# A two-layer encoder on one core: the last two steps of each block solve done for both directions together, and the next head group's inverse put elsewhere in VectorE's order

## The chip, the cores and the metric

The kernel runs on one core of a Trainium2 chip. The metric is the time of one execution in microseconds (us), median of several runs. The engines are called PE (TensorE), DVE (VectorE), ACT (ScalarE), POOL (GpSimd) and SP (SyncE, which here issues most DMAs). All data is float32. Every matmul of the program appears in the trace as two matmul instructions and two weight loads, so 16 matmuls of the code are "x32" in a row of the trace.

## The reference, cut to what matters

Two layers on 256 tokens of width 1024: dilated attention and a dense SwiGLU, then bidirectional RWKV-7 time mixing and a top-2-of-8 expert SwiGLU. The change lies in the time mixing, whose recurrence is

```
def wkv_scan(r, w, k, v, a, b, reverse):
    def step(state, inp):
        r_t, w_t, k_t, v_t, a_t, b_t = inp
        sa = jnp.einsum('bhvk,bhk->bhv', state, a_t)
        state = state * w_t[:, :, None, :] + sa[..., None] * b_t[:, :, None, :] + v_t[..., None] * k_t[:, :, None, :]
        return state, jnp.einsum('bhvk,bhk->bhv', state, r_t)
...
y_f = wkv_scan(rf, decay[0], k_dir[0], vf, -kk, kk * a[0], reverse=False)
y_b = wkv_scan(rf, decay[1], k_dir[1], vf, -kk, kk * a[1], reverse=True)
y = y_f + y_b
```

with 16 heads of 64 channels, once forward and once backward over the tokens.

## The kernel before, in words

The recurrence is computed in chunks of 128 tokens. Within a chunk the step-by-step update becomes a triangular system of 128 unknowns for each head. The heads are taken in four groups of four, `q` = 0 to 3 (`NQ` = 4); each engine has a function `head_turn(q)`, called once for each group, and executes its instructions in the order in which that function writes them. In a turn the two chunks are solved one after the other for each direction `d` (0 forward, 1 backward): the early solve (`late` = 0; first chunk of its direction), then the state, then the late solve (`late` = 1). In the same turn the inputs of the next group (`nq`) are made.

A system is solved in two parts. The 16x16 blocks on its diagonal are inverted on DVE (`inverse_rows`, `inverse_low`, `inverse_cross`, `inverse_out`), one block on each of 128 partitions. They get there by DMA: SP writes the blocks to DRAM (`xd`), reads them back as lanes (semaphore `lane_in`, two DMAs from `xd`), waits for `inv_ok`, writes the inverses out (`td`, line 742) and scatters them with eight DMAs (line 750) into `GT`, for which the next turn's PE waits (`gt_in`). What stands outside the diagonal is then done by a series of products on PE: `E` and its square `E2`, and a chain of values z0 to z5. `z1` and `z4` are copied from PSUM to SBUF by ACT, `z2`, `z3` and `z5` are added up by DVE (lines 2663 and 2670). `need(s, late, d)` is PE's wait for a value of direction `d`. Each step is made by `four(...)`, for four heads of one direction: with `by_halves` (line 847) every 128x64 product is split into two of 64 output columns on the two column halves `COLS` of the array, which alternate; z5 needs only 64 rows of output, so it is made with `run` (line 839) on one column half.

For z3, z4 and z5 the code goes over the two directions, so that the product of one direction stands beside the evacuation of the other. After the early z5, PE has transposes for the next group (lines 1262 and 1263, `operands`), and only then adds z5 to y (`early_y`, line 1303); in the last group it goes to `early_y` at once. Between the late steps PE has `state_y(0)` and `state_y(1)` (line 1303). After the late z5 comes its add to y, and then `later_pairings(nq)`: `pairings(nq, 1)`, `values` of sets 0 and 2, `pairings(nq, 3)`, `values` of sets 1 and 3. `pairings(nq, 3)` waits for `br.sb`, which DVE raises in `pairings_out(nq, 1)` (line 2605). On DVE the late part of the turn is

```
pairings_out(nq, 0)
pairings_out(nq, 2)
chain_step(z2, 27, 1)
inverse_rows(nq, 1, 4)
chain_step(z3, 30, 1)
inverse_rows(nq, 4, HB)
inverse_low()
chain_step(z5, 34, 1)
inverse_cross()
inverse_out(nq)
pairings_out(nq, 1)
```

with HB = 8; `inverse_rows(nq, 1, ...)` begins with the wait for `lane_in` and a copy (line 2623), then two small instructions for each row (lines 2627 and 2629). `inverse_low` and `inverse_cross` are two instructions each (lines 2635 and 2637).

After the four turns come the output projection, the router, and the eight experts, whose weights (167 DMAs of 2048 KB, named `mw`) stream in while PE works.

Of the kernel before, what the change touches and what calls it, by code (L numbers as in the profile page):

```python
# [22 lines left out]
P = 128  # L23
# [16 lines left out]
RH = 64  # L40
# [3 lines left out]
COLS = (slice(0, RH), slice(RH, P))  # L44
# [113 lines left out]
def build(nc, x_in, xp_in, pos_in, const_in, mask_in, vec_in, rows_in, qk_rows, qk_cols, wqkv, awo, wrkv, w0, w1, w2, a0, a1, a2,  # L158
          g1, g2, bwo, fw13, fw2, router, mw13, mw2, out):
    ctx = ExitStack()  # L160
    with ctx:
        arena = ctx.enter_context(nc.sbuf_tensor("arena", [P, WORDS], F32))
        ps = ctx.enter_context(nc.psum_tensor("ps", [P, 8, 512], F32))
# [182 lines left out]
        E2Tm = [m.take(4, P) for _ in range(2)]  # L346
# [27 lines left out]
        ze = [[lent.take(4, RH) for _ in range(2)] for _ in range(2)]  # L374
        lent = Region(0, SLOT)
        zl = [[lent.take(4, RH) for _ in range(2)] for _ in range(2)]
# [456 lines left out]
        def _(pe):  # L833
            mm = pe.matmul
# [170 lines left out]
            for hg in range(HG):  # L1005
# [142 lines left out]
                for j in range(8):  # L1148
                    h, t, c = j // 2, j % 2, hg * 8 + j
# [180 lines left out]
            def chain_of(q, late):  # L1330


                turn = [17 * late]

                def four(done, of, by, width=P, rows=slice(0, P)):

                    bank = 5 + turn[0] % 3
                    turn[0] += 1
                    for h in range(4):
                        o = ps[rows, bank, h * width:(h + 1) * width]  # L1340
                        product = by_halves if width == RH and rows == slice(0, P) else run
                        last = product(o, [(of[:, h, rows], by[:, h, :])])
                    last.then_inc(done.ps, 1)

                return four, turn

            def gt_of(d, late):
                t = 1 - d if late else d
# [1 line left out]

            def head_turn(q):
                nq = q + 1 if q + 1 < NQ else None
                four, _ = chain_of(q, 0)

                def need(s, late, d):
                    pe.wait_ge(s.sb, chain(q, late, d))
# [35 lines left out]
                for d in range(2):  # L1392
                    need(z2, 0, d)
                    four(z3, E2Tm[d], ze[d][1], RH)
                for d in range(2):
                    need(z3, 0, d)
                    four(z4, E2Tm[d], ze[d][0], RH)
                late_rows = (slice(RH, P), slice(0, RH))
                for d in range(2):
                    need(z4, 0, d)  # L1400
                    four(z5, E2Tm[d], ze[d][1], RH, late_rows[d])

                def early_y():

# [41 lines left out]
                    early_y()  # L1446
                    state()

                four, turn = chain_of(q, 1)
                mo = mo_late[q % 2]  # L1450
                four(ET, mo[0], gt_of(0, 1))
                four(E, gt_of(0, 1), mo[0])
# [34 lines left out]
                    four(z3, E2Tm[d], zl[d][1], RH)  # L1487
                state_y(0)
                pe.wait_ge(gate_sb, q + 1)
                for d in range(2):  # L1490
                    need(z3, 1, d)
                    four(z4, E2Tm[d], zl[d][0], RH)
                state_y(1)
                for d in range(2):
                    need(z4, 1, d)
                    four(z5, E2Tm[d], zl[d][1], RH, late_rows[d])
                for d in range(2):
                    need(z5, 1, d)
                    for h in range(4):
# [658 lines left out]
        def _(dve):  # L2158
# [480 lines left out]
            def inverse_low():  # L2639

                times(cross, lin[:, HB:BLK, 0:HB], inv_l[:, 0:HB, 0:HB])

            def inverse_cross():

                times(inv_l[:, HB:BLK, 0:HB], inv_l[:, HB:BLK, HB:BLK], cross)
# [8 lines left out]
            def head_turn(q):  # L2654
                nq = q + 1 if q + 1 < NQ else None

                def bank(n):
                    return ps[:, 5 + n % 3, :]

                def step(s, n, late, d, dst, src):  # L2660

                    dve.wait_ge(s.ps, chain(q, late, d))
                    dve.tensor_tensor(dst.rearrange("p a b -> p (a b)"), bank(n)[:, 0:RQ], src.rearrange("p a b -> p (a b)"), ALU.add).then_inc(s.sb, 1)  # L2663

                def step_u(n, late, d, a):

                    r = (slice(RH, P), slice(0, RH))[d]
                    a = a.rearrange("p a b -> p (a b)")[r]
                    dve.wait_ge(z5.ps, chain(q, late, d))
                    dve.tensor_tensor(a, ps[r, 5 + n % 3, 0:RQ], a, ALU.add).then_inc(z5.sb, 1)  # L2670

                def chain_step(s, n, late):
                    for d in range(2):
                        z = zl[d] if late else ze[d]
                        if s is z2:
                            dve.wait_ge(z1.sb, chain(q, late, d))
                            step(s, n + d, late, d, z[1], z[0])
                        elif s is z3:
                            dve.wait_ge(z2.sb, chain(q, late, d))
                            step(s, n + d, late, d, z[0], z[1])  # L2680
                        else:
                            dve.wait_ge(z3.sb, chain(q, late, d))
                            step_u(n + d, late, d, z[0])

                if nq:
                    keys(nq, 0)
                    keys(nq, 1)
                    scaled_a(nq, 0)
                    scaled_b(nq, 0)
                chain_step(z2, 8, 0)  # L2690
                if nq:
                    scaled_a(nq, 1)
                chain_step(z3, 10, 0)
                if nq:
                    scaled_b(nq, 1)
                chain_step(z5, 14, 0)
                if nq:
                    to_end(nq, 0)
                    to_end(nq, 1)
                dve.wait_ge(St.ps, q + 1)  # L2700
                for d in range(2):
                    for f in range(2):
                        r = slice(f * RH, f * RH + RH)
                        dve.tensor_tensor(S0[d][r, f::2, :], ps[r, 5 + 16 % 3, 2 * d * RH:2 * (d + 1) * RH].rearrange("p (a n) -> p a n", a=2),
                                          pm[q % 2][d][r].unsqueeze(2).broadcast_to([RH, 2, RH]), ALU.mult).then_inc(St.sb, 1)
                if nq:
                    off_blocks(nq, 0)
                    off_blocks(nq, 1)
                dve.wait_ge(z0.sb, 4 * (q + 1))
                for d in range(2):  # L2710
                    z = z0l[d].rearrange("p a b -> p (a b)")
                    dve.wait_ge(KS.ps, 2 * q + d + 1)
                    dve.tensor_tensor(z, bank(19 + d)[:, 0:RQ], z, ALU.add).then_inc(KS.sb, 1)
                if nq:
                    off_blocks(nq, 2)
                    off_blocks(nq, 3)
                    pairings_out(nq, 0)
                    pairings_out(nq, 2)
                chain_step(z2, 27, 1)
                if nq:  # L2720
                    inverse_rows(nq, 1, 4)
                chain_step(z3, 30, 1)
                if nq:
                    inverse_rows(nq, 4, HB)
                    inverse_low()
                chain_step(z5, 34, 1)
                if nq:
                    inverse_cross()
                    inverse_out(nq)
                    pairings_out(nq, 1)  # L2730
                    pairings_out(nq, 3)
# [487 lines left out]
```

## Time and profile before

| | |
|---|---|
| median of 3 runs | 1739.38 us (1739.1 to 1740.3) |
| profiled execution | 1740.53 us, span 1738.6 us |
| PE busy | 1681.5 us (97%) |
| DVE, ACT, POOL busy | 837.4, 336.4, 219.5 us |
| recurrence (four turns) | from about 654 us to about 869 us of the span |
| experts | from about 908 us to the end |

Times in rows are us from the start of the span. In a timeline row the first number is the start and the second the duration of a merged piece; "[2.16 <-DVE ...]" is the idle time of the engine before the piece and who ended it. A matmul's own duration, some 0.22 us, overlaps its neighbours; the rate is seen in the distance from the start of a piece to the start of the next.

### The profile page before, as it was taken

How to read it: one execution, taken by the hardware profiler on the slowest of the kernel's cores; microseconds unless marked ns; L12 is line 12 of the kernel's file. 1: busy time of each engine (PE TensorE's matmuls, PEld its weight loads, DVE VectorE, ACT ScalarE, POOL GpSimd, SP SyncE). 2: the span in 40 equal slices, each digit the busy share in tenths (PEclk: the TensorE clock that was granted, in tenths of full speed). 3: DMA queues.
4: the chain of work that ended last, by engine and by line, in shares of the span. 5: the costliest groups of instructions: out<-in, count | busy, mean ns of one | idle time of the engine just before them, and what ended most of it. 6: DMA issues, size and time to landing. Idle time of an engine off the chain costs nothing.

```text
span 1738.6 us, 31939 instructions
## 1 busy us (share of the span) xinstructions
PE 1681.5 (97%) x13592; PEld 1107.6 (64%) x13592; DVE 837.4 (48%) x1889; ACT 336.4 (19%) x721; POOL 219.5 (13%) x301
## 2 busy tenths in 40 slices
PE   8999998999998999899899999999999999999997
PEld 6888886688644558788856555555555555555553
DVE  6656653555658446867334333443333333333332
ACT  3334323122102315434320000000001000010100
POOL 2431340000001413642300000000000000000000
PEclk9999999999999999999989999999999999999999
DMA  8542427453642011100686999999999999999996
GB/s 322 200 154 89 167 76 242 153 186 148 209 145 97 28 28 23 32 15 17 250 325 258 383 385 427 427 426 426 427 427 426 427 427 426 427 427 426 427 427 263
DMA packets 111553, 460.47 MB, mean 265 GB/s; under 512 B 28064, under 2 KB 57008, under 8 KB 89776
## 3 DMA queue, kind: packets, MB, share of 16 engines
q1 hardware_dynamic: 109360, 457.60, 66.3%
q8 instruction: 110, 1.80, 0.4%
q10 hardware_dynamic: 2048, 0.78, 0.2%
q14 instruction: 35, 0.29, 0.1%
HBM read 456.26 MB, written 2.10 MB: 264 GB/s over the span
## 4 chain that ended last, share of the span: by engine, by line
PE 87%; DMA 5%; DVE 4%; ACT 2%; issue 1%; SPq 0%; POOL 0%; DVEq 0%
PE ps L1650 20%; PE ps L839 15%; PE ps L1021 12%; PE ps L893 10%; PE ps L1623 10%; PE ps L1660 6%; DMA arena<-mw 4%; PE ps L1630 3%; PE ps L847 2%; PE ps L1189 2%; PE ps L885 1%; PE ps L1547 1%; PE ps L913 1%; PE ps L1035 1%; PE ps L1303 1%
## 5 line engine op out<-in xcount | busy, mean ns | idle before, releaser
L1650 PE MATMUL ps<-arena 128*64 128x256 f32 x3584 | 397.7, 380 | 5.9 <-DMA arena<-mw 5.9
L1650 PEld LDWEIGHTS ps<-arena 128*64 128x64 f32 x3584 | 256.7, 137 | 159.8 <-issue 30.1
L839 PE MATMUL ps<-arena 128*128 128x128 f32 (+12 forms) x1914 | 305.4, 330 | 9.6 <-DVE arena L2837 2.3
L2967 DVE TENSOR_TENSOR arena<-arena,ps 64x256 f32<-64x256 f32 x140 | 59.5, 425 | 460.0 <-ACT arena L2136 459.9
L839 PEld LDWEIGHTS ps<-arena 128*128 128x128 f32 (+4 forms) x1914 | 221.5, 188 | 77.7 <-issue 57.9
L1021 PE MATMUL ps<-arena 128*128 128x256 f32 x952 | 210.7, 379 | 0.1
L1623 PE MATMUL ps<-arena 128*64 128x512 f32 x896 | 203.0, 597 | 3.7 <-DMA arena<-mw 1.9
L1021 PEld LDWEIGHTS ps<-arena 128*128 128x128 f32 x952 | 178.5, 190 | 23.8 <-issue 0.5
L893 PE MATMUL ps<-arena 128*128 128x256 f32 (+1 forms) x714 | 189.0, 425 | 0.0
L2136 ACT ACTIVATE arena<-ps 64x256 f32<-64x256 f32 x140 | 52.8, 377 | 681.3 <-PE ps L1650 590.7
L893 PEld LDWEIGHTS ps<-arena 128*128 128x128 f32 x714 | 134.8, 190 | 50.6 <-issue 34.4
L1623 PEld LDWEIGHTS ps<-arena 128*64 128x64 f32 x896 | 60.4, 136 | 124.9 <-issue 119.9
L2945 DVE STREAM_TRANSPOSE arena<-arena 32x128 f32<-32x128 f32 x448 | 136.3, 304 | 7.3
L1660 PE MATMUL ps<-arena 128*32 128x256 f32 x1792 | 102.5, 381 | 0.0
L2368 DVE TENSOR_TENSOR arena<-arena 128x1024 f32<-128x1024 f32 (+3 forms) x92 | 86.0, 959 | 22.0 <-PE ps L893 20.9
L1660 PEld LDWEIGHTS ps<-arena 128*32 128x32 f32 x1792 | 55.4, 110 | 44.4 <-issue 10.8
L847 PE MATMUL ps<-arena 128*64 128x64 f32 x1408 | 55.0, 232 | 7.3 <-DVE arena L2663 5.4
L847 PEld LDWEIGHTS ps<-arena 128*64 128x64 f32 x1408 | 48.2, 144 | 18.5 <-issue 13.4
L2956 DVE STREAM_TRANSPOSE arena<-arena 32x64 f32<-32x64 f32 x224 | 53.3, 238 | 3.6
L1630 PE MATMUL ps<-arena 128*32 128x256 f32 x896 | 54.1, 382 | 0.0
L2027 ACT ACTIVATE arena<-ps 128x512 f32<-128x512 f32 (+1 forms) x80 | 40.4, 517 | 52.0 <-PE ps L839 25.6
L1630 PEld LDWEIGHTS ps<-arena 128*32 128x32 f32 x896 | 26.6, 109 | 26.2 <-issue 10.7
(288 smaller groups left out, 1374.0 us busy)
## 6 DMA issues: line engine op xcount, KB each, us to landing
arena<-mw SPq DMA_DIRECT2D x167, 2048.0 KB, 27.0
arena<-wqkv SPq DMA_DIRECT2D x35, 1024.0 KB, 7.4
arena<-fw SPq DMA_DIRECT2D x32, 1024.0 KB, 7.4
arena<-wrkv SPq DMA_DIRECT2D x12, 1024.0 KB, 7.3
arena<-awo SPq DMA_DIRECT2D x4, 1024.0 KB, 6.3
arena<-bwo SPq DMA_DIRECT2D x4, 1024.0 KB, 9.2
arena<-mw SPq DMA_DIRECT2D x2, 1024.0 KB, 38.6
arena<-rows SPq DMA_DIRECT2D x4, 384.0 KB, 4.6
```

Of the source, the lines that this page charges most:

```text
L839: last = mm(o, a, b, start=(n == 0), stop=(n == len(pairs) - 1))
L847: last = mm(o[c], a[:, c], b, start=(n == 0), stop=(n == len(pairs) - 1))
L893: last = mm(ps[:, bank, 0:b.shape[2]], a[:, k, :], b[:, k, :], start=(start and k == 0), stop=(stop and k == n - 1), skip_group_check=True)
L1021: last = mm(ps[:, bank, 0:256], a[:, k, :], b[:, k, :], start=(start and k == 0), stop=(stop and k == 3), skip_group_check=True)
L1623: last = mm(ps[r, 5, :], hidT[:, g % 2, k, 0:64], w[:, k, a * 512:(a + 1) * 512], start=(first and k == 0), stop=(end and k == 3), skip_gr ...
L1630: last = mm(ps[r, 6, 0:256], hidT[:, g % 2, k, 64:CAP], w[:, k, a * 256:(a + 1) * 256], start=(first and k == 0), stop=(end and k == 3), s ...
L1650: last = mm(ps[r, g % 4, 0:256], picked[:, b, k, 0:64], w[:, k, a * 256:(a + 1) * 256], start=(k == 0), stop=(k == KB - 1))
L1660: last = mm(ps[r, (7, 4)[p % 2], 0:256], picked[:, b, k, 64:CAP], pair[a % 2][:, k, a // 2 * 256:a // 2 * 256 + 256], start=(k == 0), stop ...
L2368: dve.tensor_tensor(out, a, b, op).then_inc(sums_ok, 1)
L2945: last = dve.transpose(o[:, :, :, 32 * i:32 * i + 32], src[:, :, :, j, :])
L2956: last = dve.transpose(o[:, a, :, 64:CAP], src[:, :, j, :])
L2967: dve.tensor_tensor(hid_e[RH:P, p % 2, i, :], sg_e[RH:P, j % 2, :], ps[RH:P, bank, 0:256], ALU.mult).then_inc(hide_sb, 1)
```

## The change

The z4 and z5 products of both directions are put into one loop each, and PE waits once, for direction 1's value, ahead of each. z4 uses only the 64 contraction rows that its result needs (`r = COLS[d]`), so that each matmul takes 64 rows and 64 columns, a quarter of the array, and four following ones take the four quarters. z5 keeps 128 rows and alternates the two column halves, one for each direction. The semaphore is raised for both directions at the end of the loop. On DVE the parts of the next group's inverse are spread otherwise over the late solve.

```
+                def z4_of_both(z):
+                    banks = [5 + (turn[0] + d) % 3 for d in range(2)]
+                    turn[0] += 2
+                    for h in range(4):
+                        for a in range(2):
+                            for d in range(2):
+                                r, c = COLS[d], COLS[(a + d) % 2]
+                                last = mm(ps[c, banks[d], h * RH:(h + 1) * RH], E2Tm[d][r, h, c], z[d][0][r, h, :], start=True, stop=True)
+                                if h == 3 and a == 1:
+                                    last.then_inc(z4.ps, 1)
+                def z5_of_both(z):
...
+                    for h in range(4):
+                        for d in range(2):
+                            r = (slice(RH, P), slice(0, RH))[d]
+                            last = mm(ps[r, banks[d], h * RH:(h + 1) * RH], E2Tm[d][:, h, r], z[d][1][:, h, :], start=True, stop=True)
+                            if h == 3:
+                                last.then_inc(z5.ps, 1)
...
-                for d in range(2):
-                    need(z3, 0, d)
-                    four(z4, E2Tm[d], ze[d][0], RH)
-                late_rows = (slice(RH, P), slice(0, RH))
-                for d in range(2):
-                    need(z4, 0, d)
-                    four(z5, E2Tm[d], ze[d][1], RH, late_rows[d])
+                need(z3, 0, 1)
+                z4_of_both(ze)
+                need(z4, 0, 1)
+                z5_of_both(ze)
...
                     pairings_out(nq, 0)
+                    inverse_rows(nq, 1, 4)
                     pairings_out(nq, 2)
                 chain_step(z2, 27, 1)
                 if nq:
-                    inverse_rows(nq, 1, 4)
+                    inverse_rows(nq, 4, 6)
                 chain_step(z3, 30, 1)
                 if nq:
-                    inverse_rows(nq, 4, HB)
-                    inverse_low()
+                    inverse_rows(nq, 6, HB)
                 chain_step(z5, 34, 1)
                 if nq:
+                    inverse_low()
                     inverse_cross()
                     inverse_out(nq)
```

The late solve on PE is changed in the same way as the early one, with `state_y(1)` still between z4 and z5.

On PE, in the late solve of a turn, the order is (L847: z3 and before the change z4; L839 64x64: z5 before; L1353 and L1364: the new z4 and z5; L1303: adds to y):

```order
-L847 MATMUL ps<-arena 64x64 x16
-L1303 MATMUL ps<-arena 64x64 x8
-L839 MATMUL ps<-arena 64x64 x8
+L1353 MATMUL ps<-arena 64x64 x16
+L1303 MATMUL ps<-arena 64x64 x8
+L1364 MATMUL ps<-arena 64x64 x8
 L1303 MATMUL ps<-arena 64x64 x16
```

The counts are unchanged; z4 and z5 now are single loops over both directions.

On DVE before, from `pairings_out(nq, 2)` (the first three rows) through the z2 step (L2663), three rows of the inverse, and the z3 step:

```order
L2605 TENSOR_TENSOR arena<-ps,arena 128x512
L2607 TENSOR_TENSOR arena<-ps,arena 128x512
L2608 TENSOR_TENSOR arena<-ps,arena 128x512
L2663 TENSOR_TENSOR arena<-ps,arena 128x256 x2
L2623 COPY arena<-arena 64x256
L2627 TENSOR_TENSOR arena<-arena 128x2
L2629 TENSOR_REDUCE arena<-arena 128x2
L2627 TENSOR_TENSOR arena<-arena 128x8
L2629 TENSOR_REDUCE arena<-arena 128x2x2
L2627 TENSOR_TENSOR arena<-arena 128x18
L2629 TENSOR_REDUCE arena<-arena 128x2x3
L2663 TENSOR_TENSOR arena<-ps,arena 128x256 x2
```

And on DVE with the change, from the copy that begins the inverse (line 2641 is line 2623 before; 2623 to 2626 are 2605 to 2608, 2681 is 2663):

```order
L2641 COPY arena<-arena 64x256
L2645 TENSOR_TENSOR arena<-arena 128x2
L2647 TENSOR_REDUCE arena<-arena 128x2
L2645 TENSOR_TENSOR arena<-arena 128x8
L2647 TENSOR_REDUCE arena<-arena 128x2x2
L2645 TENSOR_TENSOR arena<-arena 128x18
L2647 TENSOR_REDUCE arena<-arena 128x2x3
L2623 TENSOR_TENSOR arena<-ps,arena 128x512
L2625 TENSOR_TENSOR arena<-ps,arena 128x512
L2626 TENSOR_TENSOR arena<-ps,arena 128x512
L2681 TENSOR_TENSOR arena<-ps,arena 128x256 x2
```

The first seven instructions of the inverse, the wait for `lane_in` with them, moved ahead of `pairings_out(nq, 2)` and of the z2 step.

Around the z5 step (L2670 before, L2688 now), before:

```order
L2629 TENSOR_REDUCE arena<-arena 128x2x7
L2635 TENSOR_TENSOR arena<-arena 128x512
L2637 TENSOR_REDUCE arena<-arena 128x64
L2670 TENSOR_TENSOR arena<-ps,arena 64x256 x2
L2635 TENSOR_TENSOR arena<-arena 128x512
L2637 TENSOR_REDUCE arena<-arena 128x8x8
```

and with the change:

```order
L2647 TENSOR_REDUCE arena<-arena 128x2x7
L2688 TENSOR_TENSOR arena<-ps,arena 64x256 x2
L2653 TENSOR_TENSOR arena<-arena 128x512
L2655 TENSOR_REDUCE arena<-arena 128x64
L2653 TENSOR_TENSOR arena<-arena 128x512
L2655 TENSOR_REDUCE arena<-arena 128x8x8
```

`inverse_low` moved from ahead of the z5 step to behind it.

## Rows read from the trace of the kernel before

**Rows 1.** The page: shares of the chain that ended last, by engine.
```profile
PE 87%; DMA 5%; DVE 4%; ACT 2%; issue 1%; SPq 0%; POOL 0%; DVEq 0%
```

**Rows 2.** Windows after the recurrence: busy by engine, granted clock, DMA share, GB/s.
```profile
890.00:900.00 10.00, 10.00 (x30) 4.82 (x29) 3.01 (x7) 1.81 (x4) 0.55 (x1) 1.00 0.24 48
1120.00:1150.00 30.00, 30.00 (x324) 16.99 (x321) 13.48 (x43) 2.64 (x7) 0.00 (x0) 1.00 1.01 427
```

**Rows 3.** Waits of PE from 640 to 870 us: total us, times, longest us.
```profile
PE ps L1303 <- DVE arena L2670: 6.8, 4, 2.2
```

**Rows 4.** Timeline of the early solve of group 0: z3 and z4, z5, then transposes.
```profile
670.89 2.44 PE L847 MATMUL ps<-arena 128*64 128x64 f32 x64
671.69 0.89 DVE L2663 TENSOR_TENSOR arena<-ps,arena 128x256 f32<-128x256 f32 x2
672.90 0.85 ACT L2027 ACTIVATE arena<-ps 128x256 f32<-128x256 f32 x2 [1.46 <-PE ps L847]
673.34 1.15 PE L839 MATMUL ps<-arena 128*64 128x64 f32 x16
674.41 0.33 PE L1262 MATMUL ps<-arena 128*128 128x128 f32 x1
```

**Rows 5.** Timeline of the early solve of group 3: z3 step, then add to y.
```profile
848.31 0.89 DVE L2663 TENSOR_TENSOR arena<-ps,arena 128x256 f32<-128x256 f32 x2 [0.47 <-PE ps L847]
851.22 1.15 PE L1303 MATMUL ps<-arena 128*64 128x64 f32 x32
```

**Rows 6.** Timeline of PE, late solve of group 0: z3, z4, add of z5, pairings(1,3).
```profile
696.84 1.15 PE L847 MATMUL ps<-arena 128*64 128x64 f32 x32
698.98 1.15 PE L847 MATMUL ps<-arena 128*64 128x64 f32 x32 [0.52 <-DVE arena L2663]
703.51 1.15 PE L1303 MATMUL ps<-arena 128*64 128x64 f32 x32 [2.16 <-DVE arena L2670]
708.45 1.58 PE L839 MATMUL ps<-arena 64*128 64x128 f32 x16
```

**Rows 7.** Timeline of DVE in the same stretch.
```profile
693.95 0.69 DVE L2605 TENSOR_TENSOR arena<-ps,arena 128x512 f32<-128x512 f32 x1 [2.42 <-PE ps L839]
...
696.02 0.74 DVE L2663 TENSOR_TENSOR arena<-ps,arena 128x256 f32<-128x256 f32 x2
...
698.41 0.76 DVE L2663 TENSOR_TENSOR arena<-ps,arena 128x256 f32<-128x256 f32 x2
...
701.27 1.01 DVE L2635 TENSOR_TENSOR arena<-arena 128x512 f32<-128x512 f32 x1
...
703.03 0.88 DVE L2670 TENSOR_TENSOR arena<-ps,arena 64x256 f32<-64x256 f32 x2
...
707.09 0.69 DVE L2605 TENSOR_TENSOR arena<-ps,arena 128x512 f32<-128x512 f32 x1
```

**Rows 8.** Windows of half a us with the last bytes read from `xd`.
```profile
692.50:693.00 0.50, 0.50 (x7) 0.50 (x6) 0.00 (x0) 0.50 (x1) 0.00 (x0) 1.00 0.20 66
817.50:818.00 0.50, 0.50 (x7) 0.38 (x7) 0.00 (x0) 0.20 (x2) 0.00 (x0) 1.00 0.02 4
```

**Rows 9.** Window of PE alone in the early solve of group 1 (busy, clock).
```profile
733.00:734.00 1.00, 0.86 (x16) 0.50 0.29 89
```

**Rows 10.** Timeline of PE, late solve of group 1: add of z5, pairings(2,3).
```profile
765.62 1.15 PE L1303 MATMUL ps<-arena 128*64 128x64 f32 x32 [2.18 <-DVE arena L2670]
...
772.10 1.58 PE L839 MATMUL ps<-arena 64*128 64x128 f32 x16
```

**Rows 11.** The chain of work from group 2 to 3: the inverse is written out.
```profile
831.07 1.71 DMA td<-arena
```

**Rows 12.** Timeline of PE: first product of group 3.
```profile
839.31 3.84 PE L839 MATMUL ps<-arena 128*128 128x128 f32 x32 [0.48 <-DMA arena<-td]
```

**Rows 13.** Timeline of PE, late solve of group 3: z3, add of z5.
```profile
863.53 1.15 PE L847 MATMUL ps<-arena 128*64 128x64 f32 x32
...
867.61 1.15 PE L1303 MATMUL ps<-arena 128*64 128x64 f32 x32 [0.30 <-DVE arena L2670]
```

More of the change, by code:

```diff
@@ L1343, in four @@
                     last.then_inc(done.ps, 1)
-                return four, turn
+                def z4_of_both(z):
[9 more added lines that the diff above has]
+                def z5_of_both(z):
+                    banks = [5 + (turn[0] + d) % 3 for d in range(2)]
+                    turn[0] += 2
+                    for h in range(4):
[4 more added lines that the diff above has]
+                                last.then_inc(z5.ps, 1)
+                return four, turn, z4_of_both, z5_of_both
             def gt_of(d, late):
@@ L1352, in head_turn @@
                 nq = q + 1 if q + 1 < NQ else None
-                four, _ = chain_of(q, 0)
+                four, _, z4_of_both, z5_of_both = chain_of(q, 0)
                 def need(s, late, d):
@@ L1447, in head_turn @@
                     state()
-                four, turn = chain_of(q, 1)
+                four, turn, z4_of_both, z5_of_both = chain_of(q, 1)
                 mo = mo_late[q % 2]
@@ L1489, in head_turn @@
                 pe.wait_ge(gate_sb, q + 1)
-                for d in range(2):
-                    need(z3, 1, d)
-                    four(z4, E2Tm[d], zl[d][0], RH)
+                need(z3, 1, 1)
+                z4_of_both(zl)
                 state_y(1)
-                for d in range(2):
-                    need(z4, 1, d)
-                    four(z5, E2Tm[d], zl[d][1], RH, late_rows[d])
+                need(z4, 1, 1)
+                z5_of_both(zl)
                 for d in range(2):
```

## The prediction

> **What bounds the kernel now.** I read the page first: PE makes up 87% of the chain that ended last [rows 1]. The change lies in four turns of over 50 us each, so the first question is whether time won or lost there reaches the end. The windows after the recurrence answer it. At 1120 to 1150 us the DMA engines are full, 427 GB/s at a share of 1.01, so the end of the kernel there is a matter of bytes; but at 890 to 900 us the share is 0.24 [rows 2]: the weights wait for room, which PE frees as it goes. The stream therefore starts when PE's work lets it, and what the recurrence gives or takes I pass on one for one.
>
> Then I read the waits of PE inside the turns. The largest is the add of z5 to y behind DVE's z5 step: 6.8 us in four waits, 2.2 the longest [rows 3]. It has a cause outside the solve: in the late solve of groups 0 to 2 DVE makes rows 4 to 7 of the inverse and `inverse_low` ahead of the z5 step, which starts only at 703.03 and lets PE go at 703.51 after 2.16 us of idling [rows 6, 7]. The early solves have hardly such a wait: between z3 at 670.89 and the transposes at 674.41 PE goes from one direction's product to the other's [rows 4].
>
> **Prices.** The merged timeline gives the rates. The 32 instructions of z3 or z4 take 1.15 us from the first start to the last end [rows 6]; less 0.22 for the last, that is 31 steps of 30 ns on two alternating column halves. A result reaches its reader about 0.25 us after the last start, DVE needs 0.44 us for a direction (0.89 for two), ACT 0.85 for two, and PE starts 0.05 us after its value [rows 4]. z5 as interleaved column halves: 16 x 30 ns = 0.48 us. z4 on quarters is not in this trace. If the two row halves overlap as the column halves do, a step is 15 ns; if they don't, 30 ns, as now. I take 25 ns, nearer to the only row of such small products: 0.80 us instead of 0.95.
>
> The Trainium skill, "TensorE: Matmul & The Clock Gate", section "Wait — 56ns, not 53.3ns?", says that starts never come closer than about 25 ns however small the matmul is. The 30 ns of the trace agrees as far as it goes; by that rule quarters would be worth 0.8 us for z4.
>
> **Early solve, group 0.** The new z4 waits for both z3 steps. DVE's pair ends at 671.69 + 0.89 = 672.58, so z4 starts at 672.65 and its last product at 673.45. Both directions are raised together: ACT runs from 673.67 to 674.52 (before: 672.90 to 673.75 [rows 4]), since direction 0 is no longer copied during direction 1's product. z5 from 674.57 to 675.05, where the transposes stood at 674.41. **+0.65 us.** Nothing hides it: the transposes are queued behind z5 on PE, ACT's copies behind them. In groups 1 and 2 PE is at half clock here [rows 9], where a step by column halves is twice as long and quarters can win most of what the joint wait costs: **+0.1 us** each.
>
> **Early solve, group 3.** No transposes stand behind z5. DVE's pair ends at 849.20 [rows 5]; z4 849.25 to 850.05, ACT 850.27 to 851.12, z5 851.17 to 851.65, z5 step of direction 0 from 851.87 to 852.31, add at 852.36 instead of 851.22 [rows 5]. **+1.15 us.**
>
> **Late solves of groups 0 to 2.** First the wait that is added. Rows 1 to 3 of the inverse, 1.6 us (696.76 to 698.41 [rows 7]), move into a hole of 2.42 us ahead of 693.95 [rows 7], which would hide them; but they begin with the wait for `lane_in`, and the last bytes from `xd` come at about 693.0 in group 0 and just after 817.5 in group 2 [rows 8], as far ahead of the same work there. The copy starts there at 693.15, the rows end at 694.75, and `pairings_out(nq, 2)` starts 0.8 us late. Behind it stand the z2 steps, and PE's z3: 0.4 us late (696.84 was set by the gate product). In group 1 I read them off a little earlier against PE, and count 0.05 us.
>
> Let S be the start of z3. z4 waits for both z3 steps: S + 2.13, as now (698.98 - 696.84 [rows 6]), since DVE now makes only rows 4 and 5 ahead of the z3 steps. z4 to S + 2.93, ACT S + 3.15 to 4.00, z5 S + 4.05 to 4.53, DVE's z5 steps S + 4.75 to 5.63, add of z5 at S + 5.24. It was S + 6.67 (703.51): the wait shrinks by 1.4 us. But `pairings(nq, 3)` stands 4.94 us later (708.45) [rows 6] and needs `pairings_out(nq, 1)` of DVE, which is behind the whole inverse. DVE after the change: z5 steps end S + 5.63, `inverse_low` 1.76 (701.27 to 703.03), then cross and out as before, 707.09 - 703.91 = 3.18 [rows 7], so S + 10.57 instead of S + 10.25; `br.sb` 0.7 later. PE comes at S + 10.2 and waits until S + 11.3; before it went at S + 11.61. So of 1.4 us won at z5 only 0.3 is left, against 0.4 lost at S. **Group 0: +0.1 us.**
>
> Group 1 differs: there the half clock fell on the work behind the 2.18 us hole, and from the add to `pairings(nq, 3)` PE took 6.48 us instead of 4.94 [rows 10]. Without that hole, or with PE waiting for DVE there anyhow, the 1.5 us and the 0.3 go. The inverse leaves DVE 0.35 us later, and the DMAs behind it now hold the next turn's products; I give a third back: **-1.2 us.**
>
> Group 2 is bound by these DMAs already: inverse out at 831.07 [rows 11], first product of group 3 at 839.31 after 0.48 us of waiting for them [rows 12], 8.24 us in which PE's speed counts for nothing. The inverse is 0.4 (S) + 0.3 late, and DMAs and products with it: **+0.8 us**, whatever PE has won.
>
> **Late solve, group 3.** DVE has nothing else there, so there was nothing to free. z3 at 863.53, add of z5 at 867.61: 4.08 us [rows 13]. Now: z3 steps end S + 1.7, z4 to S + 2.55, ACT to 3.62, z5 to 4.15, DVE's first step to 4.81, add at S + 4.86: **+0.8 us.**
>
> Sum: 0.65 + 0.1 + 0.1 + 1.15 for the early solves, 0.1 - 1.2 + 0.8 + 0.8 for the late ones: +2.5 us. **The clock** comes on top. In group 1 the half clock cost 6.48 - 4.94 = 1.5 us behind a hole of 2.2 us; in group 0 the same hole brought none [rows 6, 10]. Those holes go, but new ones come: in group 3's early solve PE idles 0.7 + 1.1 + 0.7 us within 4 us, in group 0's 0.7 + 1.1. I count one new stretch, and since part of the work behind it waits for ACT anyhow, at 1.1 us: +3.6. The profiled execution took 1740.53 us for a span of 1738.6, and lies 1.15 us above the median; the difference goes onto the median: 1739.4 + 3.6 = **1743.0 us**.
>
> **The rivals.**
> A. Quarters overlap fully (15 ns a step): z4 takes 0.48 us. Six terms shrink by 0.32 us, the sum is +0.6 without new half clock, +1.7 with it: 1740 to 1741. For it: column halves do overlap here. Against: nothing shows steps below 30 ns.
> B. Faster: the inverse doesn't hold PE. If the DVE chain behind the late z5 is shorter than I make it (POOL's group norm starts earlier and is out of the way of cross and out), so that `br.sb` and `gt_in` come no later than PE wants them, the 1.4 us at z5 come through in three groups and the half clock's 1.5 us in two: -4.2 - 3.0 + 2.0 (early) + 0.8 = -4.4, 1735.0. It decides where `inverse_out` ends before S + 9.2; my sum has S + 10.5, and the wait for `lane_in` speaks against it too.
> C. More clock lost: two or three new half-clock stretches at 1.1 to 1.5 us each, and the old ones in the early solves stay: +5.5 to +7, 1745 to 1746.5. For it: each early solve now has a joint hole before z4 and before z5.
> D. Quarters are slower than halves, because the array empties when the kind of tile changes. Three changes of tile a solve at one matmul's 0.22 us are 0.66 us in eight solves, 5.3 us; of it 3.5 on the path: 1746.5. In the trace the change from 128x64 to 128x128 tiles costs no more than a tenth (673.34 to 674.41 holds z5 and a wait [rows 4]).
> The Trainium skill, "TensorEngine Tiling (Array Packing)", section "Key Properties", says that changing the tiling mode drains TensorE: that is rival D, and speaks against this change; no row here has 64x64 tiles.
>
> **Chances.** A measurement here tells a difference from 0.2% on, 3.5 us. My forecast lies at that bound, so its cases fall on both sides: forecast 0.45 (half of it slower by over 0.2%), A 0.2 (same), C 0.15 and D 0.08 (slower), B 0.12 (faster). Slower 0.225 + 0.15 + 0.08 = 0.46; same 0.42; faster 0.12. The likeliest case alone: 1741.5 to 1744.5. The range leaves out the far half of B and of D: 1737.5 to 1747.
>
> **What would show it.** Right: in group 0's early solve the transposes 0.5 to 0.9 us later after z3 than 3.52; one wait of some 1.1 us between z4 and z5; in the late solves the wait for L2670's successor down from 2.2 to about 0.7, and a new one of about 1 us for line 2623 ahead of `pairings(nq, 3)`; a DVE wait for `lane_in` on the copy; group 3's first product waiting over 1 us for `td`; the 167 weight DMAs unchanged. Wrong: z4 in 0.5 us (A), `pairings(nq, 3)` without a wait (B), 0.50 clock in more than four stretches (C), z4 above 1.2 us (D).

## The result and the profile after

The changed kernel takes 1743.8 us (median of ten runs, 1741.9 to 1747.6), the kernel before 1739.8 us in ten runs beside them: a ratio of 1.0027 with a 95% interval of 1.0019 to 1.0035, so 4 to 5 us slower. 1743.0 was forecast. The profiled execution has a span of 1741.9 us. One execution of each kernel is traced, so where a stretch of low clock falls is known for that execution alone; times and ratios are of all runs.

The early solve of group 0 after the change, from a timeline of all engines (L1353 is the new z4, L1364 the new z5, L2681 the z3 step, L2045 ACT's copy of z4):

```profile
671.43 1.15 PE L847 MATMUL ps<-arena 128*64 128x64 f32 x32
672.24 0.89 DVE L2681 TENSOR_TENSOR arena<-ps,arena 128x256 f32<-128x256 f32 x2
673.18 0.69 PE L1353 MATMUL ps<-arena 64*64 64x64 f32 x32 [0.60 <-DVE arena L2681]
673.93 0.66 ACT L2045 ACTIVATE arena<-ps 128x256 f32<-128x256 f32 x2 [1.94 <-PE ps L1353]
674.64 0.69 PE L1364 MATMUL ps<-arena 128*64 128x64 f32 x16 [0.76 <-ACT arena L2045]
675.25 0.33 PE L1262 MATMUL ps<-arena 128*128 128x128 f32 x1
```

From z3 to the transposes it is 3.82 us; in [rows 4] it was 3.52. The reader is to see two things. z4 is fast: 32 instructions in 0.69 us, less 0.22 for the last, are 31 steps of 15 ns, half of what column halves take [rows 6]. And around it stand two holes, 0.60 and 0.76 us, that were not there: the product that used to fill each was the other direction's.

PE's waits from 640 to 880 us, beside the 6.8 us of [rows 3]:

```profile
PE ps L847 <- DVE arena L2681: 3.9, 4, 1.8
PE ps L1353 <- DVE arena L2681: 3.9, 8, 0.7
PE ps L839 <- DMA arena<-td: 3.1, 1, 3.1
PE ps L1364 <- ACT arena L2045: 3.0, 4, 0.8
PE ps L1303 <- DVE arena L2688: 3.0, 5, 0.6
PE ps L839 <- DVE arena L2623: 2.7, 3, 0.9
```

Each row gives the total in us, the number of waits and the longest. The wait for the z5 step (L2688) fell to less than half. In its place came the joint waits (L1353, L1364), the wait of `pairings(nq, 3)` for DVE (L2623), and one of 3.1 us for `td`.

The late solve of group 1 shows where the change wins (a timeline of PE; its counterparts are in [rows 10]):

```profile
760.05 1.15 PE L847 MATMUL ps<-arena 128*64 128x64 f32 x32
...
764.63 1.15 PE L1303 MATMUL ps<-arena 128*64 128x64 f32 x32 [0.61 <-DVE arena L2688]
...
770.52 1.58 PE L839 MATMUL ps<-arena 64*128 64x128 f32 x16 [0.88 <-DVE arena L2623]
```

From the add of z5 to `pairings(nq, 3)` it takes 5.89 us with a wait of 0.88 in it; before it took 6.48 at half clock. From z3 on it is 10.5 us; before, with z3 at 758.93, 13.2.

Then the end of group 2 and the start of group 3, PE and the chain of work:

```profile
823.25 1.15 PE L847 MATMUL ps<-arena 128*64 128x64 f32 x32 [0.17 <-DVE arena L2681]
...
841.15 5.47 PE L839 MATMUL ps<-arena 128*128 128x128 f32 x32 [3.06 <-DMA arena<-td]
...
850.99 1.15 PE L847 MATMUL ps<-arena 128*64 128x64 f32 x32 [0.22 <-DVE arena L2681]
```
```profile
833.20 1.71 DMA td<-arena
```

PE comes early and waits 3.06 us instead of 0.48 for the same DMAs [rows 12]; the inverse leaves DVE at 833.2, 10.0 us after z3, before 9.5 (821.54 to 831.07 [rows 11]). The 32 products behind the wait take 5.47 us instead of 3.84 [rows 12].

The clock (windows of PE: length, busy, granted clock, DMA share, GB/s):

```profile
732.00:736.00 4.00, 2.55 (x62) 0.52 0.24 66
736.00:740.00 4.00, 4.00 (x36) 0.63 0.02 4
...
792.00:796.00 4.00, 2.03 (x40) 0.70 0.01 4
796.00:800.00 4.00, 3.24 (x54) 0.50 0.00 0
800.00:804.00 4.00, 4.00 (x28) 0.52 0.00 0
840.00:844.00 4.00, 2.85 (x14) 0.67 0.83 242
```

The same windows of the kernel before:

```profile
732.00:736.00 4.00, 3.32 (x60) 0.61 0.19 55
736.00:740.00 4.00, 3.74 (x39) 0.96 0.00 0
792.00:796.00 4.00, 2.83 (x40) 0.79 0.02 4
796.00:800.00 4.00, 3.98 (x63) 0.78 0.00 0
800.00:804.00 4.00, 3.74 (x71) 1.00 0.02 4
```

A granted clock of 0.50 is the lower level, 1.2 GHz, where 1.00 is 2.4. By windows of 0.1 us, the early solves of groups 1 and 2 had it for 3.4 us each before (732.9 to 736.3 and 794.3 to 797.7). Now it lasts from 732.1 to 739.0 and from 793.6 to 803.8, 6.8 and 10.2 us. It stands anew behind the wait for `td` (841.4 to 844.8), and is gone from the two late solves that had it before (767 and 828 us).

In both kernels PE idles ahead of z3 there, for the z2 step. In the changed kernel the clock fell during z3, ahead of both joint waits:

```profile
731.49 1.47 PE L847 MATMUL ps<-arena 128*64 128x64 f32 x32 [1.76 <-DVE arena L2681]
733.65 1.13 PE L1353 MATMUL ps<-arena 64*64 64x64 f32 x32 [0.69 <-DVE arena L2681]
```
```profile
732.00:732.20 0.20, 0.20 (x13) 0.83 0.47 118
732.20:732.40 0.20, 0.20 (x10) 0.50 0.50 118
```

So it is the hole ahead of z3 behind which the clock fell (1.76 us now, 1.78 before), and the joint waits come while it is low. In group 0, with the same two joint holes but no such hole ahead of z3, it stayed at 1.00.

The gains and losses, from one marked piece to the next in the two traces:

| stretch | before | after | difference |
|---|---|---|---|
| early, group 0: z3 to transposes | 3.52 | 3.82 | +0.3 |
| early, group 1: z3 to the first products behind the transposes | 7.13 | 8.13 | +1.0 |
| early, group 2: the same | 6.68 | 8.99 | +2.3 |
| early, group 3: z3 to add of z5 | 3.71 | 4.46 | +0.75 |
| late, group 0: z3 to `pairings(nq, 3)` | 11.61 | 10.82 | -0.8 |
| late, group 1: the same | 13.17 | 10.47 | -2.7 |
| group 2: late z3 to group 3's first product | 17.77 | 17.90 | +0.1 |
| group 3: first product to early z3 | 8.20 | 9.84 | +1.6 |
| late, group 3: z3 to add of z5 | 4.08 | 4.55 | +0.5 |

That is +3.1; the output projection begins 4.7 us later (869.46 and 874.16). Of the rest, 0.55 us was there before the first turn began (a wait of PE for ACT ends at 642.19 before and at 642.74 after), so it isn't the change's: the turns took 4.15 us longer, 231.4 us from that wait to the projection instead of 227.3. Another 0.6 lies ahead of z3 in the early solve of group 2, where PE came earlier and waited 1.77 us for DVE instead of 1.17. The span is 3.3 us longer: 1.4 us came back ahead of the experts, where a half-clock stretch of the router was shorter (903.5 to 917.2 before, 909.6 to 919.9 after).

### The profile page after: what moved, and what is told of

It is laid out like the page before. It is cut to its first block, busy times and chain, and to the rows that moved or that the text cites. A ratio compares the mean times of both kernels' runs of the same rounds, so it can differ in the third digit from the quotient of the medians.

```text
span 1741.9 us, 31942 instructions
## 1 busy us (share of the span) xinstructions
PE 1677.7 (96%) x13592; PEld 1102.5 (63%) x13592; DVE 836.5 (48%) x1889; ACT 336.2 (19%) x721; POOL 222.5 (13%) x301
## 4 chain that ended last, share of the span: by engine, by line
PE 87%; DMA 5%; DVE 4%; ACT 2%; issue 1%; SPq 0%; POOL 0%; DVEq 0%
PE ps L1668 20%; PE ps L839 15%; PE ps L1021 12%; PE ps L893 10%; PE ps L1641 10%; PE ps L1678 6%; DMA arena<-mw 4%; PE ps L1648 3%; PE ps L847 2%; PE ps L1189 2%; PE ps L885 1%; PE ps L1565 1%; PE ps L1035 1%; PE ps L913 1%; PE ps L1015 1%
## 5 line engine op out<-in xcount | busy, mean ns | idle before, releaser
L1668 PEld LDWEIGHTS ps<-arena 128*64 128x64 f32 x3584 | 256.8, 137 | 159.1 <-issue 30.7
L839 PE MATMUL ps<-arena 128*128 128x128 f32 (+12 forms) x1786 | 296.0, 336 | 14.5 <-DMA arena<-td 3.1
L839 PEld LDWEIGHTS ps<-arena 128*128 128x128 f32 (+4 forms) x1786 | 213.6, 191 | 82.1 <-issue 57.2
L1641 PEld LDWEIGHTS ps<-arena 128*64 128x64 f32 x896 | 60.4, 136 | 125.5 <-issue 119.9
L1678 PEld LDWEIGHTS ps<-arena 128*32 128x32 f32 x1792 | 55.4, 110 | 44.4 <-issue 10.8
L2045 ACT ACTIVATE arena<-ps 128x512 f32<-128x512 f32 (+1 forms) x80 | 39.5, 516 | 58.5 <-PE ps L839 30.3
L847 PE MATMUL ps<-arena 128*64 128x64 f32 x1152 | 44.2, 229 | 5.7 <-DVE arena L2681 3.9
L847 PEld LDWEIGHTS ps<-arena 128*64 128x64 f32 x1152 | 38.3, 140 | 16.0 <-issue 10.8
```

The source lines that it names most:

```text
L839: last = mm(o, a, b, start=(n == 0), stop=(n == len(pairs) - 1))
L847: last = mm(o[c], a[:, c], b, start=(n == 0), stop=(n == len(pairs) - 1))
L1641: last = mm(ps[r, 5, :], hidT[:, g % 2, k, 0:64], w[:, k, a * 512:(a + 1) * 512], start=(first and k == 0), stop=(end and k == 3), skip_gr ...
L1668: last = mm(ps[r, g % 4, 0:256], picked[:, b, k, 0:64], w[:, k, a * 256:(a + 1) * 256], start=(k == 0), stop=(k == KB - 1))
L1678: last = mm(ps[r, (7, 4)[p % 2], 0:256], picked[:, b, k, 64:CAP], pair[a % 2][:, k, a // 2 * 256:a // 2 * 256 + 256], start=(k == 0), stop ...
```

## The experiments

**Theory 1**: quarters are cheap, but the joint waits leave PE without work; the holes cost their length in groups 0 and 3 and make the half clock last in groups 1 and 2; what DVE's new order wins in the late solves is largely lost again to the inverse's end and the wait for `td`. **Theory 2**: the loss is all of DVE's new order. All ratios are to the kernel before on the same chip, which had medians of 1740.8, 1739.5 and 1739.5 us in the three rounds of experiments.

**PE's part alone** (`e1_pe_only`), DVE as before:

```
                     pairings_out(nq, 0)
-                    inverse_rows(nq, 1, 4)
                     pairings_out(nq, 2)
...
-                    inverse_rows(nq, 4, 6)
+                    inverse_rows(nq, 1, 4)
                 chain_step(z3, 30, 1)
                 if nq:
-                    inverse_rows(nq, 6, HB)
+                    inverse_rows(nq, 4, HB)
+                    inverse_low()
                 chain_step(z5, 34, 1)
                 if nq:
-                    inverse_low()
                     inverse_cross()
```

> The PE part alone (z4 and z5 of both directions in one loop, early and late), DVE in the order of before. Theory 1 (the joint waits make holes on PE, and behind the holes of the early solves of groups 1 and 2 the half clock lasts longer): early solves +0.25, +1, +2.3, +0.75 us as between the two traces, late solves of groups 0 to 2 unchanged, since the z5 step still stands behind inverse_low, group 3 late +0.5: +3 to +5 us. Theory 2 (the loss is all of DVE's new order, by the wait for lane_in and the later inverse; quarters of the array make the joint steps cheap): 0 to +1 us.

Measured: 1746.1 us, 1.0035 (1.0023 to 1.0047): +6 us by the ratio, +5.3 by the medians, at or above the upper edge of theory 1, and no less than the whole change. Theory 2 falls.

**DVE's part alone** (`e2_dve_only`), PE's code as before:

```
-                need(z3, 0, 1)
-                z4_of_both(ze)
-                need(z4, 0, 1)
-                z5_of_both(ze)
+                for d in range(2):
+                    need(z3, 0, d)
+                    four(z4, E2Tm[d], ze[d][0], RH)
+                for d in range(2):
+                    need(z4, 0, d)
+                    four(z5, E2Tm[d], ze[d][1], RH, late_rows[d])
```

and the same in the late solve.

> DVE's new order alone, PE as before. Theory 1: the add of z5 waits about 0.7 us instead of 2.2 in groups 0 to 2; half a us won in group 0, about 2 in group 1 where the half clock goes, nothing or a loss of up to 1.5 in group 2, bound by the DMAs of td: -2.5 to 0 us. Theory 2: +3 us, as the whole change.

Measured: 1739.1 us, 0.9992 (0.9982 to 1.0003): no difference that is clear, if any a gain of 1.4 us. Its profile has the 3.1 us of waiting for `td` as well. The two halves add up: 1.0035 and 0.9992 to 1.0027.

**Early solves alone** (`e3_early_only`, joint on PE in the early solves, DVE as before) and **late solves alone** (`e4_late_only`, joint on PE in the late solves, with DVE's new order).

> Only the early solves with joint z4 and z5, all else as before. Theory 1: +2.5 to +4.3 us, and in groups 1 and 2 the half clock lasts for more than one stretch of 3.4 us behind z3. Theory 2: 0 to +1 us. z4 takes 0.69 us for its 32 instructions in either.

Measured: 1745.6 us, 1.0026 (1.0014 to 1.0039), some 4.5 us. The early solves alone carry the whole loss. In the trace the half clock lasts 6.8 us in each of groups 1 and 2, and 3.4 us more stand in the early solve of group 3 (from 857.0), where the changed kernel's trace has none.

> Only the late solves changed, with joint z4 and z5 and DVE's new order; early solves as before. Theory 1: -0.8 in group 0, -2.7 in group 1, in group 2 the wait for td of about 3 us takes what is won and the half clock follows on it, late group 3 +0.5: in all -3 to 0 us against before. Theory 2: about +3 us, as the whole change.

Measured: 1741.1 us, 1.0001 (0.9991 to 1.0010): at the upper edge of what theory 1 expected, far from theory 2's 3 us. The joint steps cost something in the late solves too: this run lies 1.6 us above DVE's order alone, and PE's part alone 1.6 us above the early solves alone. Either difference is within its intervals.

**The holes filled** (`e5_holes_filled`): the changed kernel with matmuls of no use, whose result nothing reads.

```
+            def keep_busy(at, n):
+                for _ in range(n):
+                    mm(ps[:, 5 + at % 3, RQ:2 * RQ], ident, const[:, C_CEN:C_CEN + RQ], start=True, stop=True, skip_group_check=True)
...
                 need(E2T, 0, 1)
+                if q in (1, 2):
+                    keep_busy(10, 3)
                 for d in range(2):
                     need(z2, 0, d)
...
+                keep_busy(12, 1)
                 need(z3, 0, 1)
                 z4_of_both(ze)
+                keep_busy(14, 1)
                 need(z4, 0, 1)
                 z5_of_both(ze)
```

> The changed kernel with matmuls of no use put into the holes of PE: three of 128 x 256 ahead of z3 in the early solves of groups 1 and 2 (1.28 us in a hole of 1.8), and one (0.43 us) ahead of each joint wait of each early solve. They write to columns that nothing reads. If the half clock comes of the holes: the stretches of 5.5 and 10 us in groups 1 and 2 shrink to at most 3.4 each or go, and the time falls by 1 to 4 us against the changed kernel although work was added. If the half clock is chance, or the holes themselves are the whole price: same or up to 1 us slower.

Measured: 1737.0 us, 0.9989 (0.9980 to 0.9998). Nearly 7 us less than the changed kernel, by work that was added: more than the 1 to 4 expected. The same stretches in its profile:

```profile
732.00:736.00 4.00, 3.43 (x64) 1.00 0.10 30
736.00:740.00 4.00, 3.74 (x85) 1.00 0.00 0
788.00:792.00 4.00, 3.91 (x47) 1.00 0.00 0
792.00:796.00 4.00, 3.39 (x63) 1.00 0.00 0
796.00:800.00 4.00, 3.74 (x80) 1.00 0.02 4
```

The clock stays at 1.00 through both early solves. The waits for values are the same (z4 in group 1 still follows the z3 step by 0.1 us), so that the difference is the clock's and not the holes' own. Some 1.4 to 2.2 us of it, an estimate from `e9_fill_z3` below, is the price of the 3.4 us that the kernel before had in each of the two solves as well. The run fills the hole ahead of z3 and the joint holes together; none fills only one kind in the changed kernel.

**`inverse_low` first in group 2** (`e6_low_first`), else as changed:

```
                     inverse_rows(nq, 6, HB)
+                    if nq == NQ - 1:
+                        inverse_low()
                 chain_step(z5, 34, 1)
                 if nq:
-                    inverse_low()
+                    if nq < NQ - 1:
+                        inverse_low()
                     inverse_cross()
```

> The changed kernel with inverse_low of group 3's inverse ahead of the late z5 step of group 2, all else as changed. DVE idles 1.3 us there now. If the wait of 3.1 us for td at the start of group 3 is made by where the inverse stands on DVE: the inverse ends 1.3 us earlier, the wait falls to about 1.8, and the half clock behind it may go: -1.3 to -3 us against the changed kernel. If the wait has another cause (SP, the DMAs): no change.

Measured: 1742.9 us, 1.0019 (1.0010 to 1.0028), some 1.4 us less than the changed kernel by the ratios, whose intervals overlap; in its trace the half clock of group 2's early solve is also 6.8 us and not 10.2. From late z3 to group 3's first product it is 17.0 us instead of 17.9, as the inverse ends 1.1 us earlier; so the inverse does set that product. But the wait itself fell only to 2.6 us, since `pairings(nq, 3)` no longer waits for DVE either and PE comes earlier too, and the half clock stands behind it as before.

**Joint, but on column halves** (`e7_joint_halves`):

```
-                                r, c = COLS[d], COLS[(a + d) % 2]
-                                last = mm(ps[c, banks[d], h * RH:(h + 1) * RH], E2Tm[d][r, h, c], z[d][0][r, h, :], start=True, stop=True)
+                                c = COLS[(a + d) % 2]
+                                last = mm(ps[c, banks[d], h * RH:(h + 1) * RH], E2Tm[d][:, h, c], z[d][0][:, h, :], start=True, stop=True)
```

> The changed kernel with z4 still joint for both directions, but each product over all 128 rows on column halves, so without quarters. z4 takes 1.15 us for its 32 instructions instead of 0.69. If the quarters are worth what their rate says: +0.5 us in the early solves at full clock, +1 at half clock, nothing in the late solves of groups 0 to 2 beyond what DVE hides, +0.5 in group 3's: +2 to +4 us against the changed kernel. If the joint waits alone set the time: 0 to +1.

Measured: 1747.9 us, 1.0041 (1.0028 to 1.0054): by the ratios 2.4 us more than the changed kernel. Its z4 in the early solve of group 0, from the timeline of PE:

```profile
674.85 1.15 PE L1353 MATMUL ps<-arena 128*64 128x64 f32 x32 [0.59 <-DVE arena L2681]
```

The quarters are worth 0.46 us a solve at full clock, and without them the joint form would have been worse still.

**PE as before, DVE's order, `inverse_low` first in group 2** (`e8_old_pe_low_first`): the edits of the second and the sixth experiment together.

> PE as before, DVE's new order with inverse_low ahead of the late z5 step in group 2 only. From the run with DVE's order alone (1739.1) less 1.3 to 2.5 us for the wait for td: 1736.5 to 1738, against 1740.8 before. If that wait is not worth its 3 us: 1739.

Measured: 1736.9 us, 0.9979 (0.9969 to 0.9988): 3.7 us faster than the kernel before by the ratio, 2.6 by the medians. PE in the late solve of group 0:

```profile
696.74 1.15 PE L847 MATMUL ps<-arena 128*64 128x64 f32 x32
...
701.18 1.15 PE L1303 MATMUL ps<-arena 128*64 128x64 f32 x32 [0.33 <-DVE arena L2693]
...
707.06 1.58 PE L839 MATMUL ps<-arena 64*128 64x128 f32 x16 [0.87 <-DVE arena L2628]
```

From z3 to the add of z5 it is 4.44 us; with the joint steps and the same order on DVE it was 4.93 in the changed kernel. The old form, one direction after the other, is the faster one in the late solve too; `pairings(nq, 3)` comes 10.32 us after z3 instead of 10.82.

**e8 with matmuls ahead of z3** (`e9_fill_z3`): the three of `keep_busy(10, 3)` in groups 1 and 2.

> The run with PE as before, DVE's new order and inverse_low first in group 2 (e8, 0.9979 of before), and three matmuls of no use ahead of z3 in the early solves of groups 1 and 2. If the half clock comes of the hole ahead of z3: the two stretches of 3.4 us go and with them 1.1 us each: -2 us against e8, 0.9967 of before. If it doesn't: 0.998.

Measured: 1734.7 us, 0.9971 (0.9962 to 0.9980): some 5 us less than the kernel before. Against e8 it is 2.2 us less by the medians and 1.4 by the ratios, where 2 was expected; the two intervals overlap. The windows about z3 in group 1 (z3 starts at 729.92 in e8, at 731.99 here), first of e8, then of this kernel:

```profile
728.00:730.00 2.00, 0.23 (x4) 0.81 0.28 75
730.00:732.00 2.00, 2.00 (x36) 0.50 0.51 136
```
```profile
728.00:730.00 2.00, 2.00 (x22) 1.00 0.26 71
730.00:732.00 2.00, 1.49 (x8) 1.00 0.43 114
```

In this trace the clock is 1.00 in all four turns, though a wait of 0.77 us still follows z3.

**The changed kernel with all of it** (`e10_changed_filled_low_first`):

```
+                if q == NQ - 1:
+                    keep_busy(0, 6)
                 pe.wait_ge(gt_in, 128 * (q + 1))
```

with the edits of e5 and e6.

> The changed kernel with all holes filled as in e5, with inverse_low first in group 2, and with six matmuls of no use (2.6 us) ahead of the wait for td at the start of group 3. e5 was 0.9989 of before. Low first gives 0.8, the half clock behind the wait for td 1.5 us if it goes: 0.9975 of before. If the fill ahead of td does nothing: 0.9984.

Measured: 1737.2 us, 0.9987 (0.9977 to 0.9996), no better than e5, where 0.9975 was expected. In its trace the half clock is gone behind the wait for `td` too: the 32 products there take 3.73 us, in e5 5.39, and the four turns are 1.0 us shorter than e5's. The runs don't show that gain.

**e8 with the first rows of the inverse put back** (`e11_rows_back`):

```
                     pairings_out(nq, 0)
-                    inverse_rows(nq, 1, 4)
                     pairings_out(nq, 2)
                 chain_step(z2, 27, 1)
                 if nq:
-                    inverse_rows(nq, 4, 6)
+                    inverse_rows(nq, 1, 4)
                 chain_step(z3, 30, 1)
                 if nq:
-                    inverse_rows(nq, 6, HB)
+                    inverse_rows(nq, 4, HB)
```

> e8 with rows 1 to 3 of the inverse back behind the z2 step, so that pairings_out(nq, 2) no longer stands behind the wait for lane_in; rows 4 to 7 ahead of the z5 step. If that wait costs 0.2 to 0.4 us a group and the hole it fills is worth no more: same as e8 or 0.5 us faster. If the hole is worth its 0.8 us of DVE's time, since the inverse ends later against z3: 0.5 to 1.5 us slower than e8.

Measured: 1739.2 us, 0.9998 (0.9989 to 1.0006), 3.3 us more than e8 by the ratios and twice what was expected. From z3 to `pairings(nq, 3)` it takes 10.8 us in groups 0 and 1, in e8 10.3 and 10.0. That is 1.3 us. But from PE's wait ahead of the first turn to the output projection the two traces have the same 224.5 and 224.6 us, so the traces don't show where the rest of the difference lies.

**e9 with matmuls ahead of the wait for `td`** (`e12_fill_z3_td`): the `keep_busy(0, 6)` of e10 added.

> e9 with six more matmuls of no use ahead of the wait for td at the start of group 3, where PE idles 3.2 us and runs at half clock behind it. If the half clock there comes of the wait: another -1.5 us against e9. If not: same as e9.

Measured: 1734.8 us, 0.9966 (0.9953 to 0.9978): no difference from e9. In the profile of e9 the half clock did not stand behind that wait (of 2.4 us) in the first place, so this run doesn't tell what it costs where it does.

**All runs side by side.** The mean granted clock is the mean over all runs of a kernel; the turns are from PE's wait for ACT ahead of the first to the output projection, and the half clock is that of the early solves of groups 1 and 2, both in the one trace.

| run | ratio | mean clock | turns, us | half clock, us |
|---|---|---|---|---|
| before | 1 | 0.990 to 0.991 | 227.3 | 3.4, 3.4 |
| changed kernel | 1.0027 | 0.988 | 231.4 | 6.8, 10.2 |
| e1, PE's part | 1.0035 | 0.987 | 233.7 | 6.8, 6.8 |
| e2, DVE's part | 0.9992 | 0.990 | 226.6 | 3.4, 3.4 |
| e3, early solves | 1.0026 | 0.987 | 233.3 | 6.8, 6.8 |
| e4, late solves | 1.0001 | 0.991 | 227.5 | none, 3.4 |
| e5, changed, filled | 0.9989 | 0.993 | 225.9 | none, none |
| e6, changed, low first | 1.0019 | 0.989 | 230.2 | 6.8, 6.8 |
| e7, joint on halves | 1.0041 | 0.988 | 236.2 | 6.8, 10.2 |
| e8, old PE, low first | 0.9979 | 0.991 | 224.6 | 3.4, 3.4 |
| e9, e8 filled | 0.9971 | 0.994 | 221.4 | none, none |
| e10, e5, low first, filled | 0.9987 | 0.994 | 224.9 | none, none |
| e11, e8, rows back | 0.9998 | 0.991 | 224.5 | 6.8, none |
| e12, e9, filled | 0.9966 | 0.994 | 221.3 | none, none |

All five kernels with joint early steps and no filling have 6.8 us or more in both solves. Of the five with the old early form and no filling, four have at most 3.4 in either; e11 has 6.8 in one, so that the old form doesn't exclude it.

## Why the prediction was right

The time and the direction were right, 1743.0 for 1743.8; of the steps some were, and two errors of opposite sign nearly cancel. That the number came so near is luck. Two of the four signs of being wrong came true, A's (z4 in 0.5 us) and, by its length, C's (the half clock in the turns came to six times 3.4 us, before to four times), and one sign of being right failed (the transposes were to come 0.5 to 0.9 us later after z3, and came 0.3 later; the wait between z4 and z5 was to be 1.1 us and was 0.76).

**Passing on one for one**: 4.7 us at the output projection, 3.3 in the span, with a shorter half-clock stretch in between. Nothing in the experiments contradicts it.

**The price of a quarter** was mis-sized: 25 ns taken, 15 measured. That was rival A's condition, and by its arithmetic the sum falls from 2.5 to 0.6 us without new half clock. The 25 ns of the Trainium skill, "TensorE: Matmul & The Clock Gate", section "Wait — 56ns, not 53.3ns?", does not hold here as a least distance of starts: 31 steps in 0.47 us, with each product on another quarter than the product before. The prediction had worked out the 15 ns, as the case in which the two row halves overlap as the column halves do, and did not take it; that case is the one that came. Rival D, the draining of TensorE at a change of tile, is refuted as far as it goes: z4 ends and the next piece on column halves starts 0.62 us after z4's start (700.00 and 700.62 in the late solve of group 0), which is 32 steps of 15 ns and at most 0.14 us more.

**Early solves.** Group 0 +0.65 forecast, +0.3 measured; group 3 +1.15 and +0.75: the mechanism, a joint wait ahead of z4 and z5, stands in the rows; the difference is mostly the quarter's price, and ACT's pair of copies, 0.66 us when both are ready against 0.85. Groups 1 and 2, +0.1 each, were the wrong step: +1.0 and +2.3. I took the half clock there as given and asked what quarters win at it; it lasted two and three times as long. e3 gives 4.5 us for the early solves alone, and e5 takes more than that away by filling the holes.

**Late solves.** The add of z5 was expected at z3 + 5.24, and came at + 4.93 (group 0); `pairings(nq, 3)` at + 11.3, came at + 10.82, with the forecast wait for DVE (0.89 us). DVE's wait for `lane_in` was there, 1.55 us ahead of the copy, but held z3 back by 0.1 to 0.2 us, not 0.4. So groups 0 and 1 won 0.8 and 2.7 us where I had +0.1 and -1.2: the term of the inverse's end was too large by half a us (z3 + 10.0 against + 10.57), and I had given back a third of group 1's gain to DMAs, which did not hold anything up; what did, for 0.6 us, was DVE's z2 step ahead of group 2's early z3. Group 2 was right in kind: bound by `td`, whatever PE wins. Late group 3: +0.8 forecast, +0.5 measured.

**The clock.** One new stretch at 1.1 us was counted, in the early solves of groups 0 or 3. It came elsewhere: as 3.4 us more in group 1, 6.8 more in group 2, and 3.4 behind the wait for `td` (+1.6 us). That is rival C's mechanism, while rival A's quarters took the price down. (C's own sum begins too high: two stretches at 1.1 us on top of +2.5 are +4.7, not +5.5.) Put together, with z3's own delay counted in: the early solves cost 4.4 us for a forecast of 2.0, the late ones gave 2.5 for a forecast of 0.5 lost, the half clock at the start of group 3 cost 1.6 where 1.1 was allowed for the clock, and 0.6 went ahead of group 2's z3. That is +4.1 against the forecast's +3.6, and the turns took 4.15 us longer.

**Rival B** did not come: DVE holds `pairings(nq, 3)` in all three groups. But e8 shows what was right in it. DVE's new order is worth something, 3.7 us by the ratio, when PE keeps its old form and the inverse that is waited for by DMA comes first.

## What to carry to other kernels

Two chains that alternate on an engine hide each other's evacuations. Putting them into one packed loop saved 0.46 us of PE time a solve and cost two holes of 0.6 and 0.8; count the holes before the packing. Look at the granted clock too: where it had fallen behind another hole just before, the stretch at the lower level was 6.8 or 10.2 us with these two holes and mostly 3.4 without them. Then a few matmuls of no use may be cheaper than the holes. An instruction put into another's gap brings its waits along, and what it frees at the end is worth only what the last consumer, here a chain of DMAs, lets through.

## What the runs showed of the hardware that was not expected

- Matmuls of 64 rows by 64 columns with 64 moving columns, each product (two instructions) on another quarter of the array than the product before, start 15 ns apart on average at full clock (0.69 us for 32 instructions), against 30 ns on alternating column halves (1.15 us).
- At the lower clock level the same 32 take 1.13 us (733.65 us, group 1): double but for the last one's latency.
- Work whose result nobody reads, 1.3 us ahead of z3 in two places and 0.43 us in eight more, made the whole kernel 6.7 us faster than without it, at a granted clock of 1.00 where it had been 0.50.
